# Hybrid decoder layer on 8 cores: the bias scratch issued behind the first products in 3 KB rows, the gate row and x behind w_out, the first four output groups side by side

**Profile.** The page is one execution under the profiler, slowest core; times in us unless marked ns, Lnnn a source line. Parts: engine busy times, 40 slices in busy tenths (PEclk is TensorE's granted clock), DMA queues, the critical chain, the costliest instruction groups (busy, mean ns, idle before and its releaser), DMA issues.

```text
span 690.6 us, 11442 instructions; the slowest of 8 cores (684.3 to 690.6 us)
## 1 busy us (share of the span) xinstructions
PE 541.5 (78%) x3746; PEld 268.3 (39%) x3746; DVE 488.2 (71%) x754; ACT 308.6 (45%) x687; POOL 53.2 (8%) x94
## 2 busy tenths in 40 slices
PE   0111115399919999999999999999996999999992
PEld 0111112244404445754455554554441344444440
DVE  1000000189954997999999898989999979747996
ACT  1000101145010236753899898999938315402211
POOL 2211103020000000000000000000021000000000
PEclk9999998589968999999999999999997999999997
DMA  8999999979950495334709736356579841062443
GB/s 145 183 185 194 180 190 190 185 235 172 179 88 1 77 150 91 58 64 91 136 10 171 136 62 124 63 101 108 98 111 207 172 171 75 29 200 77 183 166 138
DMA packets 20152, 89.76 MB, mean 130 GB/s; under 512 B 2400, under 2 KB 3584, under 8 KB 13312
## 3 DMA queue, kind: packets, MB, share of 16 engines
q0 software_dynamic: 13440, 75.54, 57.0%
q1 hardware_dynamic: 6656, 13.51, 5.9%
HBM read 139.00 MB, written 8.79 MB: 214 GB/s over the span
## 4 chain that ended last, share of the span: by engine, by line
PE 65%; DMA 23%; ACT 5%; issue 3%; SPq 1%; DVE 1%; POOL 0%; DVEq 0%; ACTq 0%; POOLq 0%
PE psf L716 39%; PE psf L897 16%; DMA wb<-wada 14%; DMA bias_scratch<-Eb 4%; DMA wres<-wslabs 3%; DMA wb<-wslabs 2%; PE psf L826 2%; PE psf L760 2%; PE psf L814 2%; SPq L585 1%; PE psf L838 1%; PE psf L866 1%; PE psf L727 1%; ACT P L984 1%; ACT Pb L994 1%
## 5 line engine op out<-in xcount | busy, mean ns | idle before, releaser
L1142 DVE SCALAR_TENSOR_TENSOR vT<-uT,cpk,vT 128x512 f32<-128x512 f32 (+1 forms) x390 | 316.2, 867 | 4.2 <-ACT vT L960 1.0
L716 PE MATMUL psf<-hT,wb 128*128 128x512 bf16 (+1 forms) x1344 | 266.3, 354 | 16.5 <-ACT qT L941 15.3
L716 PEld LDWEIGHTS psf<-hT,wb 128*128 128x128 bf16 x1344 | 115.2, 98 | 149.8 <-issue 25.4
L716 PE MATMUL psf<-chl,wb 128*128 128x2 bf16 x768 | 23.4, 164 | 94.6 <-DMA wb<-wada 94.6
L1091 DVE COPY mtmp<-psf 128x2 f32<-128x2 f32 x16 | 2.5, 158 | 117.1 <-PE psf L716 117.1
L914 ACT ACTIVATE hT<-xst,modT,s1T 128x544 bf16<-128x544 f32 (+1 forms) x32 | 26.5, 861 | 107.7 <-DVE s1T L1096 69.4
L897 PE MATMUL psf<-woutb,yTa 128*128 128x512 bf16 x256 | 60.5, 379 | 1.2 <-DVE sgcT L1203 1.2
L716 PEld LDWEIGHTS psf<-chl,wb 128*128 128x128 bf16 x768 | 22.2, 101 | 99.2 <-issue 97.9
L897 PE MATMUL psf<-woutb,sgcT 128*128 128x512 bf16 x256 | 60.5, 379 | 0.0
L984 ACT ACTIVATE P<-psf,nm 128x161 f32<-128x161 f32 x128 | 48.8, 396 | 5.4 <-DVE nm L1150 5.1
L994 ACT ACTIVATE Pb<-P,rden 128x160 bf16<-128x160 f32 x128 | 44.1, 419 | 2.0 <-PE psf L826 1.2
(11 more groups left out here) (121 smaller groups left out, 530.1 us busy)
## 6 DMA issues: line engine op xcount, KB each, us to landing
wb<-wada POOLq DMA_DIRECT2D x24, 1024.0 KB, 18.7
wb<-wslabs POOLq DMA_DIRECT2D x19, 1024.0 KB, 10.6
woutb<-wout POOLq DMA_DIRECT2D x16, 512.0 KB, 19.0
vT<-xs SPq DMA_DIRECT2D x7, 1024.0 KB, 7.6
out<-vT POOLq DMA_DIRECT2D x6, 1024.0 KB, 5.0
xst<-xT POOLq DMA_DIRECT2D x8, 608.0 KB, 30.3
xst<-xT POOLq DMA_DIRECT2D x8, 544.0 KB, 21.7
wres<-wslabs POOLq DMA_DIRECT2D x2, 1024.0 KB, 26.5
```

The lines of the kernel that those rows point to most:

```text
L716: ins = e.matmul(out, lhsT=l, rhs=r, start=(i == 0), stop=(i == len(pairs) - 1))
L1142: e.scalar_tensor_tensor(out=acc[:, lo:lo + n], in0=ub[:, 2 + j + lo:2 + j + lo + n], scalar=cpk[:, C_CW + r * 31 + j:C_CW + r * 31 + j + ...
```

**Old kernel.**

| | us |
|---|---|
| time, median of 3 | 695.95 |
| the profiled execution's own time | 692.44 |
| its span (slowest core, core 5) | 690.6 |
| spans of the 8 cores | 684.3 to 690.6 |
| TensorE busy | 541.5 (78%) |
| VectorE busy | 488.2 (71%) |
| ScalarE busy | 308.6 (45%) |
| granted clock, mean by core | 0.952 to 0.957 |

**Computes.**

```python
mod = silu(c) @ w_ada + b_ada                    # shift, scale, gate
h = x * (1 + scale) + shift
q, k, v, g_attn, glu_a, glu_b, g_conv = split(h @ w_in)
# attention: 16 heads of 64, 4 KV heads, window 128, T5 bias by distance, one sink logit for each head
y_attn = banded_sink_attention(q, k, v, rel_bias, sinks) * silu(g_attn)
# convolution: GLU, causal depthwise conv of width 31, layer norm, swish, pointwise product
u = silu(layer_norm(conv31(glu_a * sigmoid(glu_b)) + conv_b))
y_conv = (u @ w_pw + b_pw) * silu(g_conv)
y = concat([y_attn, y_conv]) @ w_out             # 2048 x 2048
out = layer_norm(ALPHA * x + gate * y)
```

**Modification.** The bias goes through DRAM as 128 rows of 4 x 192 numbers (3 KB) instead of 512 rows of 192, in 8 copies for each head; the four groups of heads lie side by side in a row, so 4 skewed loads do what 16 did. For this `rel_bias` comes with each head four times, four small products fill `Eb`, and the sinks are copied into the bias by ScalarE instead of VectorE. The store waits for the last of the units `FIRST` instead of the last of the burst. The gate row and the first x tile are issued once the last three pieces of w_out have landed, instead of after the last unit. Output groups 0 to 3 first take 11 of their 16 products each, side by side, and then the other 5 each; `stage_order` knows of this.

```diff
+SIDE = 4
+EARLY, LATE = (0, 1, 2, 3, 4, 5, 6, 9, 10, 11, 12), (7, 8, 13, 14, 15)
...
             banks = [("EM", n - 6)] if n >= 6 else [free_of(ring["last"][(2, 3, 4, 5, 0, 1)[n]])]
-            return banks + [("PW", 7), ("W", 7 if n < 16 else 15)] + [("wout", kc) for kc in range(KC)]
+            if n == 0:
+                banks = [free_of(ring["last"][(2, 3, 4, 5, 0, 1)[m]]) for m in range(SIDE)]
+            return banks + [("PW", 7), ("W", 7 if n < 16 else 15)] + [("wout", kc) for kc in (EARLY if n == 0 else range(KC))]
         if k == "bc":
-            return [("mred", 7), ("pe", units[-1])]
+            return [("mred", 7), ("wout", KC - 1)]
...
+            if k == "WO" and row[1] < SIDE:
+                return 0.216 * (len(LATE) + (SIDE * len(EARLY) if row[1] == 0 else 0))
...
-    bias = cst("bias", [128, 4, KS], F32)
+    bias = cst("bias", [128, 4, LB], F32)
-    rbt = cst("rbt", [32, 16], F32)
+    rbt = cst("rbt", [32, 64], F32)
-    Eb = sb("Eb", [16, LB], F32, o_P)
+    Eb = sb("Eb", [16, 4 * LB], F32, o_P)
...
             e.wait_ge(s_ebv, 1)
-            e.wait_ge(s_unit, unit[BURST[-1]] + 1)
-            e.dma_start(out=bass.AP(bsc_d, 0, [[QB * LB, 16], [LB, QB], [1, LB]]),
-                        in_=bass.AP(Eb, 0, [[LB, 16], [0, QB], [1, LB]])).then_inc(d_bs, 16)
+            e.wait_ge(s_unit, unit[FIRST[-1]] + 1)
+            e.dma_start(out=bass.AP(bsc_d, 0, [[8 * 4 * LB, 16], [4 * LB, 8], [1, 4 * LB]]),
+                        in_=bass.AP(Eb, 0, [[4 * LB, 16], [0, 8], [1, 4 * LB]])).then_inc(d_bs, 16)
             e.wait_ge(d_bs, 16)
-            for h in range(16):
-                e.dma_start(out=A(bias, (h // 4) * KS, [[1, KW]], (h % 4) * QB, QB),
-                            in_=bass.AP(bsc_d, h * QB * LB + QB - 1, [[LB - 1, QB], [1, KW]])).then_inc(d_bias, 16)
+            for h in range(4):
+                e.dma_start(out=A(bias, 0, [[1, 3 * LB + KW]], h * QB, QB),
+                            in_=bass.AP(bsc_d, h * QB * 4 * LB + QB - 1, [[4 * LB - 1, QB], [1, 3 * LB + KW]])
+                            ).then_inc(d_bias, 16)
...
-            e.wait_ge(s_unit, n_unit)
+            e.wait_ge(d_wo[4], 48)
             e.dma_start(out=gate_bc[:, :], in_=bass.AP(gsc_d, 0, [[0, 128], [1, D]])).then_inc(d_gb, 16)
             e.dma_start(out=tile_at(0, 0, D), in_=xs_d.ap()[0:128, :]).then_inc(d_xh, 16)
...
-            e.matmul(A(psf, 3 * 512, [[1, 128]], 0, 16), lhsT=rbt[:, :], rhs=oht[:, :], start=True, stop=True
-                     ).then_inc(s_eb, 1)
+            for g in range(4):
+                ins = e.matmul(A(psf, 3 * 512 + g * 128, [[1, 128]], 0, 16), lhsT=rbt[:, g * 16:(g + 1) * 16],
+                               rhs=oht[:, :], start=True, stop=True, skip_group_check=True)
+            ins.then_inc(s_eb, 1)
...
+                    if n == 0:
+                        for m in range(SIDE):
+                            free_bank(ring["last"][(wo_base[m // 2] + (m % 2) * 512) // 512])
+                        e.wait_ge(s_yc, 8)
+                        for m in range(SIDE):
+                            products(m, EARLY, True, False)
+                    if n < SIDE:
+                        products(n, LATE, False, True)
+                        continue
...
-                        e.wait_ge(d_bias, 256)
+                        e.wait_ge(d_bias, 64)
+                        e.activation(out=A(bias, KW, [[LB, 4]]), in_=cpk[:, C_SK:C_SK + 4], func=AF.Identity).then_inc(s_b32, 1)
...
-                if j == 12:
-                    e.tensor_copy(out=A(bias, KW, [[KS, 4]]), in_=cpk[:, C_SK:C_SK + 4]).then_inc(s_b32, 1)
```

More of the change, by code:

```diff
@@ L388, in build @@
     oh_d = dram("onehot", [32, 128])
-    rb_d = dram("rel_bias", [32, 16])
+    rb_d = dram("rel_bias", [32, 64])
     wpw_d = dram("wpw", [128, 8, 1024])
@@ L886, in _, with products @@
                     n = row[1]
-                    t8, ng = n // 4, n % 4
-                    at = wo_base[(n // 2) % 3] + (n % 2) * 512
+                    def products(n, pieces_, first, last):
+                        t8, ng = n // 4, n % 4
+                        at = wo_base[(n // 2) % 3] + (n % 2) * 512
+                        for kc in pieces_:
+                            if n == 0 and kc in (0, 7, 9, 11, 13):
+                                e.wait_ge(d_wo[wo_part(kc)], 16 * (7 if kc == 0 else 3 if kc == 13 else 2))
+                            ins = e.matmul(psf[:, at:at + 512], lhsT=(yTa if kc < 8 else sgcT)[:, kc % 8, t8 * 128:(t8 + 1) * 128],
+                                           rhs=woutb[kc][:, ng * 512:(ng + 1) * 512], start=(first and kc == pieces_[0]),
+                                           stop=(last and kc == pieces_[-1]), skip_group_check=True)
+                        if last:
+                            ins.then_inc(s_wo, 1)
+                    if n == 0:
[7 more added lines that the diff above has]
+                        continue
                     if n < 6:
-                        free_bank(ring["last"][at // 512])
+                        free_bank(ring["last"][(wo_base[n // 2] + (n % 2) * 512) // 512])
                     else:
@@ L893, in _ @@
                     e.wait_ge(s_yc, 8 if n < 16 else 16)
[L894 to L899, removed]
+                    products(n, tuple(range(KC)), True, True)
         @block.scalar
@@ L906, in _ @@
             e.wait_ge(s_set, 2)
-            e.activation(out=A(Eb, QB, [[1, 128]], 0, 16), in_=A(psf, 3 * 512, [[1, 128]], 0, 16),
+            e.activation(out=A(Eb, QB, [[LB, 4], [1, 128]], 0, 16), in_=A(psf, 3 * 512, [[128, 4], [1, 128]], 0, 16),
                          func=AF.Identity).then_inc(s_ebv, 1)
@@ L971, in _ @@
                         e.wait_ge(s_P32, 4 * i)
-                    e.activation(out=A(psf, S_BANK, [[256, 4], [1, KS]]), in_=A(bias, ITERS[i][0] * KS, [[0, 4], [1, KS]]),
+                    e.activation(out=A(psf, S_BANK, [[256, 4], [1, KS]]), in_=A(bias, ITERS[i][0] * LB, [[0, 4], [1, KS]]),
                                  func=AF.Identity, scale=-1.0).then_inc(s_bp, 1)
@@ L1376, in make_in_maps @@
     shared = dict(cT=np.ascontiguousarray(np.asarray(c, f).reshape(KC, 128).T), wada=wada, wslabs=wsl, onehot=onehot,
-                  rel_bias=np.ascontiguousarray(np.asarray(rel_bias, f)),
+                  rel_bias=np.ascontiguousarray(np.repeat(np.asarray(rel_bias, f), 4, axis=1)),
                   wpw=wpw, wout=wout, ln_g=np.asarray(ln_g, f).reshape(D), ln_b=np.asarray(ln_b, f).reshape(D),
```

**Estimate beforehand.** The kernel was taken as bound by a wait, not work, where the change acts first; 15.3 us of TensorE idling plus 2.2 of slow clock, 17.5 off 695.95, gave about 678.5; predicted 679 us, range 675 to 687.

**Effect.** The edit saved 2.4% of the run time.

The changed kernel takes 679.86 us (median of 4 runs, 679.11 to 680.37) against 695.91 us before on the same chip: ratio 0.9756, 95% interval 0.9717 to 0.9794, 16 us less. The profiled executions, 692.44 and 679.11 us, are 13.3 us apart. A ratio is worked out from the undisturbed executions and not from the two medians, so it can differ a little from their quotient: by the ratio the kernel is 17.0 us faster.

The account below looks back on a forecast made before the run.

Parts of the forecast that it names:

- The whole hole: TensorE's idle time after 190.67 us, out of banks while the Q copies wait behind the bias: all 15.3 us go.
- The slow start behind the hole: TensorE after its idle time: granted clock 0.87 over 18 us, some 2.2 us lost, to go as well.
- The shift: TensorE's earlier progress after Q, VectorE's taps and slab loads moving with it, expected to reach the end.
- The slack: Bias there near 171 us, TensorE needing its banks at 190.7: some 20 us to cover a busy DMA.
- The strongest way to no gain: VectorE's taps set the middle's length, output stage stalls several us: 692 us; chance of within 1%: 0.06.

**Why the prediction was right.**

The main cause of the measured 16 us is one wait. In the kernel before, the bias of the first attention iteration came back from its scratch at 204.6 us; ScalarE, in order, stood 27.4 us for it, and the Q copies queued behind it left TensorE without a PSUM bank for 15.3 us (12.4 to 15.5 by core): the hole. With the store of the bias issued 30.5 us earlier, behind the first products, the wait is zero. With that wait moved alone, rows and output stage as before, the kernel took 0.9751 of the time before, the same as the whole change (0.9756); with everything of the change in place but the store held until the banks had run out, it took 1.0009. With the longer rows alone and the store at its old place a wait of 2.3 to 3.2 us was left, and it took 0.9817.

- The whole hole was forecast to go, 15.3 us. It went on every core: right.
- The slow start behind the hole was forecast at 2.2 us; its own row, 0.13 of 18 us, gives 2.3. The same 160 products took 30.87 us before and 28.42 after, 2.45 (1.9 to 3.1 by core): right. The trace has a granted clock of 0.50 (1.2 GHz) in the first 4 us behind the hole, 0.87 over 18 us, and 1.00 (2.4 GHz) over the same 18 us after the change. That TensorE is slow until activity has released its clock is also what the Trainium skill says (TensorE: Matmul & The Clock Gate, "What's actually happening"), and the trace agrees.
- VectorE and the slab loads were forecast to move forward with TensorE. They did: VectorE is busy for 17.90 us of a window in which it had 7.49, the slab load that TensorE waits for next starts 16.3 us earlier, and the stretch from the burst (the block of products ahead of the hole) to the products on that slab is 17.2 us shorter, against a sum of 17.5 (15.3 for the hole, 2.2 for the slow start).
- The shift was expected to reach the end undiminished. It nearly did. On the core read, 2.6 us were given back behind that stretch: 1.2 in pointwise products that ran at a lower clock after the same idle time, 0.6 in the output stage, 0.8 in the tail. The 1.2 is scatter: by core these products took 8.36 to 9.74 us both before and after. The burst itself began 1.4 us later, but work ahead of the store's issue was already 2.6 us late, so the change is not its cause. On one chip, the kernel with the store alone moved and the one with the store held back lie 17.9 us apart by their ratios, and the hole and the slow start of the second make 17.8: there the shift reached the end whole. 679 was predicted (678.5 by the sum), 679.86 came, 16 us less by the medians and 17.0 by the ratio.
- The output part (gate row and first x tile behind w_out, four output groups side by side) was priced at nothing. Alone it measured 1.0006 (0.9974 to 1.0038): right within 0.4%, and a cost of up to 2.6 us is not excluded. The last pieces of w_out landed 7.6 us before the first output product, so putting them at the end of four groups hid nothing.
- One step was too light: the bias, in its old form but stored early, was to be there near 171, from the old 24 us for the store and 12 us for the loads. In the run with only the store moved, it came at 181 (core 0), and one core's ScalarE waited 9.3 us for it: the store was quicker (14.4 us), but the 16 short loads took 31 us among the loads of x and the weights (DMA share 0.94 from 150 to 181 us). Before, behind most of those loads, they had taken 12 us (share 0.64 from 192 to 205). The slack was some 10 us there, not 20, and 4.2 us on the core where the bias came latest before its banks ran out. In the changed kernel, with long rows, the bias was there by 156.9, so its time didn't hang on this step; that the moved store was enough by itself did, and it held by those 4.2 us.

The strongest way to no gain, that VectorE's taps set the length of the middle, didn't come about: VectorE had been waiting too, for 6.6 of the 16 us from 190 on and 10.5 of the 18 behind them. Nor did the output stage stall for several us; it gave back 0.6.

**What to carry to other kernels.**

A wait in an in-order engine costs where something behind it in the queue frees another engine's buffers: look for the engine that idles, then for what its releaser was itself waiting for, and issue that transfer as soon as its data exist. Ask how late it may land before anyone idles; here everything earlier than that was worth nothing, and the halves of a change that each bring it to that point or near it don't add up (here the moved wait gives all, the long rows alone three quarters, both together no more). A transfer's duration holds only for the traffic in which it was read: take it from a stretch as busy as the one it is moved into.

**What the runs showed of the hardware that was not expected.**

The time of the same 384 KB store followed its rows and the traffic around it:

| rows | issued at, us | us to landing |
|---|---|---|
| 512 of 768 B | 168, DMA share 1.00 up to 190 | 24.3 |
| 512 of 768 B | 135, DMA share 0.89 | 14.4 |
| 128 of 3 KB | 169, the same place in the program as the first row, DMA share 1.02 | 12.8 |
| 128 of 3 KB | 138, DMA share 0.98 | 9.0 |
| 128 of 3 KB | 192, DMA share 0.82, one slab load issued beside it | 5.7 |

The DMA share is the mean busy share of the 16 DMA engines as the profile counts it, and can come out a little over 1. With the engines full, behind the burst, a fourth of the rows about halved the time at the same 384 KB: 21.6 to 24.3 us by core in 512 rows, 12.5 to 13.9 in 128. The Trainium skill (DMA: Bandwidth & Descriptors, "Queues, rings and completion order") has each DMA engine take turns between the queues that have work, one packet of descriptors at a time; by that rule a transfer with fewer pieces would need fewer turns. The direction of the two 168 us rows agrees (24.3 against 12.8 us); no run here shows the turns themselves.

The 16 short loads back from the scratch took 2.5 to 21.4 us each to land when they were issued from 150 us on (core 0), and 1.9 to 7.7 us when issued from 193 on (core 5).
